# Half of the even layer's gate projections moved beside the delta net, and neighbourhood attention in head pairs

## The edit

NA goes through pairs of heads (two heads of one query tile, then the next tile). The score products of both heads are issued side by side, two items ahead; the bias sum and the context copy of the next item stand before the normalisation of the last; the bias is loaded by query tile; there are four probability buffers in place of three. The first four z tiles are computed within the six double steps of the delta net: seven products after mark 2 of the second direction and nine after mark 3 of the first. Their weight splits and a copy of the results to SBUF go with them. The fifth z tile stands behind the sums of squares of the delta net's norm. The output stage computes the other three, applies silu to the stored four, and keeps the products in the z tiles.

```diff
@@ -1796,12 +1796,12 @@
         with ExitStack() as s1:
             self.vwin = self.sb("na_vwin", [P, 8, 4 * P], F32, s1)
             self.na_bias = self.sbs("na_bias_sb", 2, [P, 4, 8 * NA_SPAN], F32, s1)
-            self.na_probs = Ring(self.sbs("na_probs", 3, [P, S], F32, s1))
+            self.na_probs = Ring(self.sbs("na_probs", 4, [P, S], F32, s1))
             self.na_pT = Ring(self.sbs("na_probs_t", 2, [P, 4, P], F32, s1))
             self.gath = self.sb("na_gather0", [P, 4, 8 * NA_SPAN], F32, s1)
             self.na_stat = Ring(self.sbs("na_stat", 4, [P, 4], F32, s1))
         s_na.close()
-        self.dn = sb("dn_out", [P, 4, S])
+        self.dn, self.z_early = sb("dn_out", [P, 4, S]), sb("e_z", [P, 4, S])
         with ExitStack() as s1:
             sb1 = lambda n, shape: self.sb(n, shape, F32, s1)
             self.dn_q, self.dn_k = sb1("dn_q", [P, 4, S]), sb1("dn_k", [P, 4, S])
@@ -1821,7 +1821,8 @@
                 self.dn_w.append(w)
         with ExitStack() as s1:
             sb1 = lambda n, shape: self.sb(n, shape, F32, s1)
-            self.prod = sb1("e_prod", [P, KT, S])
+            z = sb1("e_z_late", [P, 4, S])
+        self.z = [self.z_early[:, t, :] for t in range(4)] + [z[:, t, :] for t in range(4)]
 
     def modulation_sp(self, sp):
         self.behind_barrier(sp, "attention")
@@ -2130,22 +2131,12 @@
         on = self.ev.on
         self.loads_past(sp, "e_na11")
         self.behind_barrier(sp, "context")
-        for h in range(8):
+        for h, j in self.NA_WORK:
             if h >= 2:
-                sp.wait_ge(*on("na_biased", h - 2, 3))
-            sp.dma(self.na_bias[h % 2][:, :, :], self.dram["na_bias"][h]).then_inc(*self.ev.landed(f"na_bias_in{h % 2}", h))
-
-    def na_steps(self, scores, normalise, values, outputs):
-        work = [(h, j) for h in range(8) for j in range(4)]
-        for n in range(len(work) + 3):
-            if n < len(work):
-                scores(*work[n], n)
-            if 1 <= n <= len(work):
-                normalise(*work[n - 1], n - 1)
-            if 2 <= n <= len(work) + 1:
-                values(*work[n - 2], n - 2)
-            if n >= 3:
-                outputs(*work[n - 3], n - 3)
+                sp.wait_ge(*on("na_biased", h - 2, j))
+            sp.dma(self.na_bias[h % 2][:, j, :], self.dram["na_bias"][h][:, j, :]).then_inc(*self.ev.landed(f"na_bias_in{h % 2}_{j}", h))
+
+    NA_WORK = [(2 * p + e, j) for p in range(4) for j in range(4) for e in range(2)]
 
     def na_pe(self, pe):
         on, done = self.ev.on, self.ev.done
-            q = qT[r, h // 2, j * P:(j + 1) * P]
+        def scores(h, j):
+
+            pe.wait_ge(*on("act_drain", "e_na11"))
+            both = [(g, slice(64 * (g % 2), 64 * (g % 2) + 64), self.psum(pe, ("na_scores", g, j))) for g in (h, h + 1)]
             w0 = NA_START[j]
-            kw = kT[r, h // 2, :].rearrange("p (r c) -> p r c", c=64)[:, :, w0:w0 + NA_SPAN]
-            pe.wait_ge(*on("act_drain", "e_na11"))
-            pe.mm(ap[:, 0:256].rearrange("p (r c) -> p r c", c=NA_SPAN), q, kw)
-            pe.mm(ap[:, 256:512], q, self.na_kc[r, h // 2, :]).then_inc(*done("psum_full", use))
+            for g, r, ap in both:
+                kw = kT[r, h // 2, :].rearrange("p (r c) -> p r c", c=64)[:, :, w0:w0 + NA_SPAN]
+                pe.mm(ap[:, 0:256].rearrange("p (r c) -> p r c", c=NA_SPAN), qT[r, h // 2, j * P:(j + 1) * P], kw)
+            for g, r, ap in both:
+                pe.mm(ap[:, 256:512], qT[r, h // 2, j * P:(j + 1) * P],
+                      self.na_kc[r, h // 2, :]).then_inc(*done("psum_full", ("na_scores", g, j)))
 
         def values(h, j, n):
             pe.wait_ge(*on("na_prob", n))
-            self.tokens_pe(pe, ("na_pt", h, j), self.na_probs.tiles[n % 3], 4)
+            self.tokens_pe(pe, ("na_pt", h, j), self.na_probs.tiles[n % 4], 4)
 
         def outputs(h, j, n):
@@ -2187,35 +2179,54 @@
             else:
                 last.then_inc(*done("na_pt_used", n))
 
-        self.na_steps(scores, lambda *_: None, values, outputs)
+        work = self.NA_WORK
+        scores(*work[0])
+        for n in range(len(work) + 3):
+            if 2 <= n < len(work) + 2:
+                values(*work[n - 2], n - 2)
+            if n % 2 == 0 and n + 2 < len(work):
+                scores(*work[n + 2])
+            if n >= 3:
+                outputs(*work[n - 3], n - 3)
 
     def na_dve(self, v):
         on, done = self.ev.on, self.ev.done
         for t in range(12):
             self.lo_upto(v, f"e_na{t}")
 
-        def scores(h, j, n):
+        def biased(h, j, n):
             use = ("na_scores", h, j)
-            p, s, bt = self.na_probs.tiles[n % 3], self.na_stat.tiles[n % 4], self.na_bias[h % 2]
+            p, bt = self.na_probs.tiles[n % 4], self.na_bias[h % 2]
             v.wait_ge(*on("psum_full", use))
-            v.wait_ge(*on(f"na_bias_in{h % 2}", h))
-            if n >= 3:
-                v.wait_ge(*on("psum_full", ("na_pt", *divmod(n - 3, 4))))
+            v.wait_ge(*on(f"na_bias_in{h % 2}_{j}", h))
+            if n >= 4:
+                v.wait_ge(*on("psum_full", ("na_pt", *self.NA_WORK[n - 4])))
             v.tt(p[:, 0:256], self.bank(use)[:, 0:256], bt[:, j, :], ALU.add).then_inc(*done("na_biased", h, j))
-            v.wait_ge(*on("act_drain", use))
+
+        def maximum(h, j, n):
+            p, s = self.na_probs.tiles[n % 4], self.na_stat.tiles[n % 4]
+            v.wait_ge(*on("act_drain", ("na_scores", h, j)))
             v.wait_ge(*on("na_biased", h, j))
             v.rmax(s[:, 0:1], p[:, :])
             v.settle()
             v.ts(s[:, 1:2], s[:, 0:1], -1.0, None, ALU.mult).then_inc(*done("na_max", n))
 
         def normalise(h, j, n):
-            p, s = self.na_probs.tiles[n % 3], self.na_stat.tiles[n % 4]
+            p, s = self.na_probs.tiles[n % 4], self.na_stat.tiles[n % 4]
             v.wait_ge(*on("na_exp", n))
             v.recip(s[:, 3:4], s[:, 2:3])
             v.settle()
             v.ts(p[:, :], p[:, :], s[:, 3:4], None, ALU.mult).then_inc(*done("na_prob", n))
@@ -2241,11 +2252,13 @@
                 for half in range(2):
                     self.tokens_act(a, ("na_vwin", t - 8, half), 4, self.vwin[:, 4 * half:4 * half + 4, (t - 8) * P:(t - 7) * P])
 
-        def scores(h, j, n):
+        def context_scores(h, j, n):
             use = ("na_scores", h, j)
-            p, s = self.na_probs.tiles[n % 3], self.na_stat.tiles[n % 4]
             a.wait_ge(*on("na_biased", h, j))
-            a.act(p[:, 256:512], self.bank(use)[:, 256:512], ACT.Copy).then_inc(*done("act_drain", use))
+            a.act(self.na_probs.tiles[n % 4][:, 256:512], self.bank(use)[:, 256:512], ACT.Copy).then_inc(*done("act_drain", use))
+
+        def exponents(h, j, n):
+            p, s = self.na_probs.tiles[n % 4], self.na_stat.tiles[n % 4]
             a.wait_ge(*on("na_max", n))
@@ -2265,14 +2278,24 @@
                 a.act(self.na[:, h // 2, :].rearrange("p (r j c) -> p r j c", r=8, j=4),
                       self.banks[1].rearrange("p (j r c) -> p r j c", j=4, r=8), ACT.Copy).then_inc(*done("act_drain", use))
 
-        self.na_steps(scores, lambda *_: None, values, outputs)
+        work = self.NA_WORK
+        context_scores(*work[0], 0)
+        for n in range(len(work) + 3):
+            if n < len(work):
+                exponents(*work[n], n)
+            if n + 1 < len(work):
+                context_scores(*work[n + 1], n + 1)
+            if 2 <= n < len(work) + 2:
+                values(*work[n - 2], n - 2)
+            if n >= 3:
+                outputs(*work[n - 3], n - 3)
 
 
 
     def dn_sp(self, sp):
         self.behind_barrier(sp, "na")
         sp.dma(self.const_tiles["dn_consts"][:, :], self.dram["dn_consts"]).then_inc(*self.ev.landed("dn_consts_in"))
-        self.loads_past(sp, "e_dn11")
+        self.loads_past(sp, f"e_z{self.Z_BESIDE - 1}")
 
     def l2_square_act(self, a, tag, i, tile, n, index):
         on, done = self.ev.on, self.ev.done
@@ -2487,17 +2510,43 @@
                 self.l2_finish_act(a, "q", self.rms, S, 0, 11)
         v_tokens(3)
 
-    def dn_tiles(self, steps):
+
+
+    Z_BESIDE = 4
+    Z_PRODUCTS = {(2, 1): 7, (3, 0): 9}
+    Z_FINISHED = {1: 0, 2: 1, 4: 2, 5: 3}
+    Z_SPLITS = ("e_z0", "e_z0", "e_z1", "e_z2", "e_z2", "e_z3")
+
+    def z_pe(self, pe, t):
+
+        name = f"e_z{t}"
+        ap = self.psum(pe, name, t % 2)
+        hi, lo = self.weights(pe, name)
+        for k in range(KT):
+            pe.mm(ap, hi[:, k, :], self.h_lo[:, k, :], k == 0, False)
+            yield
+            pe.mm(ap, hi[:, k, :], self.h_hi[:, k, :], False, False)
+            yield
+            last = pe.mm(ap, lo[:, k, :], self.h_hi[:, k, :], False, k == KT - 1)
+            if k == KT - 1:
+                last.then_inc(*self.ev.done("psum_full", name))
+                self.used[self.chunk[name]] = name
+            yield
+
+    def dn_tiles(self, steps, beside=lambda n, k, d: None):
+
 
```

(95 more changed lines are left out.)

## The computation

```python
def even_layer(x, ctx, ...):
    hx, gate_x = adaln_in(x, c_lat, norm_g, mod_w, mod_b)
    px = hx @ w_in                     # q, k, v of NA | q, k, v of the delta net | its gates | z
    na_x = neighbourhood_attention(qx, kx, vx, kc, vc, rpb)      # 8 heads of 64
    dn_x, dn_c = bidir_gated_deltanet(...)                       # 4 heads of 128, both directions
    x_new = x + gate_x * ((jnp.concatenate([na_x, dn_x], axis=-1)
                           * jax.nn.silu(px[..., OFF_Z:])) @ w_out)

def neighbourhood_attention(...):       # per head and query
    s = jnp.concatenate([q @ k_window + bias, q @ k_context], axis=-1)
    p = jax.nn.softmax(s, axis=-1)
    return p_win @ v_window + p_ctx @ v_context

def gated_delta_chunked(...):           # per head and chunk of 64, two chunks held in one tile here
    sol = triangular_solve(lmat, rhs, unit_diagonal=True)
    # scan over chunks: v_new = u - w @ s; o = (q e^g) @ s + aqk @ v_new; s = s e^g + k^T @ v_new
```

## Baseline

| | |
|---|---|
| measured | 3356.22 us, median of 3 (3355.68 to 3357.34) |
| profiled execution | 3352.25 us, span 3350.5 us |
| granted TensorE clock, mean | 0.962 |
| busy share: PE, PEld, DVE, ACT, POOL | 92%, 73%, 56%, 34%, 8% |
| chain that ended last | PE 79%, DVE 14%, ACT 5% |
| NA items | 2344.6 to about 2439 us |
| delta net steps | 2574 to 2838 us |
| its norm | 2838 to 2855 us |
| z tiles and output projection | from 2854.67 us |

### Profiler output for the unedited kernel

The page is one execution under the profiler, slowest core; times in us unless marked ns, Lnnn a source line. Parts: engine busy times, 40 slices in busy tenths (PEclk is TensorE's granted clock), DMA queues, the critical chain, the costliest instruction groups (busy, mean ns, idle before and its releaser), DMA issues.

```text
span 3350.5 us, 38563 instructions
## 1 busy us (share of the span) xinstructions
PE 3094.1 (92%) x15794; PEld 2430.3 (73%) x15794; DVE 1865.2 (56%) x2668; ACT 1144.4 (34%) x1733; POOL 254.5 (8%) x241
## 2 busy tenths in 40 slices
PE   7999998999999999999889999979988887989997
PEld 5787776778777578887447888867656776777775
DVE  5545567555554444443666757362645555358874
ACT  4323334333333132223443223243653222333332
POOL 2000100100010100001000000000001343000000
PEclk9999999999999999999889999989998899989998
DMA  3333322332333123232003545332111000333332
GB/s 129 124 103 103 120 88 69 96 116 93 115 111 115 57 88 101 83 105 99 7 13 126 179 167 176 113 121 89 39 59 32 2 2 1 108 106 120 110 106 79
DMA packets 87462, 307.46 MB, mean 92 GB/s; under 512 B 8791, under 2 KB 22615, under 8 KB 85240
## 3 DMA queue, kind: packets, MB, share of 16 engines
q1 hardware_dynamic: 87288, 305.01, 27.4%
HBM read 290.29 MB, written 14.68 MB: 91 GB/s over the span
## 4 chain that ended last, share of the span: by engine, by line
PE 79%; DVE 14%; ACT 5%; issue 2%; POOL 0%; DMA 0%; DVEq 0%; SPq 0%; ACTq 0%; POOLq 0%
PE bank L324 77%; DVE w_lo L333 2%; DVE x_tiles L333 2%; PE bank L327 1%; DVE hy_U L333 1%; ACT w_hi L330 1%; DVE a_hy_root L347 1%; DVE rms L347 0%; DVE hy_T L333 0%; DVE hy_x L341 0%; ACT L330 0%; DVE hy_q_lo L333 0%; DVE a_hy_taps L333 0%; DVE x_tiles L341 0%; DVE tmp L341 0%
## 5 line engine op out<-in xcount | busy, mean ns | idle before, releaser
L324 PE MATMUL bank<-h_lo,w_hi 128*128 128x512 f32 x2504 | 1022.0, 408 | 89.2 <-DVE w_lo L333 60.4
L324 PE MATMUL bank<-h_hi,w_hi 128*128 128x512 f32 x2504 | 1002.7, 400 | 0.0
L324 PE MATMUL bank<-h_hi,w_lo 128*128 128x512 f32 x2504 | 1002.1, 400 | 0.0
L333 DVE TENSOR_TENSOR w_lo<-w_raw,w_hi 128x1024 fp32r<-128x1024 f32 (+1 forms) x426 | 554.3, 1310 | 245.6 <-ACT w_hi L330 237.5
L324 PEld LDWEIGHTS bank<-h_lo,w_hi 128*128 128x128 f32 x2504 | 478.3, 191 | 255.0 <-issue 79.0
L324 PEld LDWEIGHTS bank<-h_hi,w_lo 128*128 128x128 f32 x2504 | 477.7, 191 | 117.4
L324 PEld LDWEIGHTS bank<-h_hi,w_hi 128*128 128x128 f32 x2504 | 478.8, 191 | 113.9 <-issue 3.6
L330 ACT ACTIVATE w_hi<-w_raw 128x1024 fp32r<-128x1024 f32 (+1 forms) x426 | 458.8, 1093 | 217.3 <-PE bank L324 143.2
L333 DVE TENSOR_TENSOR tmp<-bank,rstd 128x512 f32<-128x512 f32 x96 | 66.1, 689 | 311.9 <-PE bank L324 311.9
L333 POOL TENSOR_TENSOR rms<-rms,square 128x512 f32<-128x512 f32 x61 | 84.9, 1391 | 1661.2 <-ACT square L330 1660.5
L341 DVE SCALAR_TENSOR_TENSOR x_tiles<-bank,x_tiles 128x512 f32<-128x512 f32 x64 | 44.1, 690 | 191.8 <-PE bank L324 191.8
(11 more groups left out here) (395 smaller groups left out, 4208.9 us busy)
## 6 DMA issues: line engine op xcount, KB each, us to landing
w_raw<-in_ffn_gate SPq DMA_DIRECT2D x88, 512.0 KB, 4.3
w_raw<-in_ffn_up SPq DMA_DIRECT2D x88, 512.0 KB, 3.6
w_raw<-in_ffn_down SPq DMA_DIRECT2D x64, 704.0 KB, 4.2
w_raw<-in_dft_f SPq DMA_DIRECT2D x24, 512.0 KB, 3.5
w_raw<-in_e_mod SPq DMA_DIRECT2D x24, 512.0 KB, 3.7
w_raw<-in_o_mod SPq DMA_DIRECT2D x24, 512.0 KB, 3.7
w_raw<-in_e_na SPq DMA_DIRECT2D x20, 512.0 KB, 3.4
w_raw<-in_e_dn SPq DMA_DIRECT2D x20, 512.0 KB, 3.5
```

The costliest lines, as they stand in the source:

```text
L324: return self.issue(lambda e: e.matmul(out, lhs, rhs, start=start, stop=stop, **kw))
L333: return self.issue(lambda e: e.tensor_tensor(out, a, b, op))
```

## A guess before measuring

TensorE was taken as the limit nearly everywhere, attention items becoming bound by a VectorE and ScalarE loop; 13 + 22.6 - 2 + 5 - 2, about 37 us off 3356, and perhaps a higher clock, gave 3317 us, range 3300 to 3333.

## Measured

Run time went down by 1.6%.

The changed kernel takes 3301.19 us (3299.71 to 3302.81, 4 runs) against 3355.95 us before (3353.61 to 3357.34): a ratio of 0.9838, 95% interval 0.9821 to 0.9855, so 54.8 us less. The profiled execution has a span of 3299.5 us.

The account below looks back on a forecast made before the run.

Parts of the forecast that it names:

- the overlap of two heads: Neighbourhood attention: score products of a head pair, on different row halves of the array, overlap, saving 0.3 us an item.
- the gate products in the gaps: Delta net double steps: 7 and 9 products fit gaps of 1.65 and 2.13 us; ninety-six leave the later stage, 22.6 us.
- the fifth z tile in the wait for the reciprocal: Delta net's norm: 24 gate products, 5.6 us, go into a wait of 5.37 us and save 5 us.
- the clock in the delta net: Fewer TensorE gaps may keep the clock up; the forecast time is 3317 us after a sum of about 37 off 3356.
- a higher clock: Range allowance towards a faster kernel: 15 us more gain if the clock is higher.
- overshoot: Delta net gaps: 2 us given back from the 22.6 us of products moved out of the later stage.
- Fewer gaps may also keep the clock up: Remark after the sum of about 37 us off 3356, leading to the forecast of 3317 us.
- the order of VectorE and ScalarE: Attention: the new order closes a loop of about 2.1 us; an item falls from 2.66 to about 2.25 us.
- the loop of maximum, negation, exponential and context copy: Attention item: 0.69, 0.15, 0.72 and 0.38 us, about 2.1 us in all, closed by the new order.
- The tail: Norm and output stage: 22.6 us of products moved out, 5 us from the fifth tile, 2 us lost in output.
- The output stage: Less TensorE time is left there to hide activations, splits and weight loads: 2 us lost.
- The other side: Half-clock products overrun delta net gaps (22 us back), attention bound by ScalarE and VectorE (8 us): 3364 us; slower 0.03.

## Afterwards

### Why the prediction came out right, and where its sum was off

The forecast was 3317 us, about 39 us less, in a range of 3300 to 3333; the kernel takes 3301.2, 54.8 us less, 1.2 us inside the lower edge of the range. The direction held, and so did the overlap of two heads, the gate products in the gaps and the fifth z tile in the wait for the reciprocal. The forecast was short by 16 us: the clock in the delta net was put at 2 us, and attention at 13 us with the wrong engine as its limit. That the time still lies in the range is luck in part. The range had 15 us for a higher clock alone; the clock took about 8 us of them more than the forecast gave it, and 7.5 us came from attention, for which it had no room upward.

**Main cause.** Gate products fill time in which TensorE stood still in the delta net, and so add almost no time there; they also keep its clock up: with only the z tiles moved the kernel took 3320.6 us, 34 us less. The score products of two heads run at the same time on the two halves of the array's rows: with only attention changed it took 3334.6 us, 20 us less.

**Gate products hide in the gaps: right.** The forecast put 7 and 9 products of 0.235 us into waits of 1.65 and 2.13 us for VectorE. The waits shrank to 0.37 us each, and the stretch between the two groups of the inversion grew only from 3.71 to 3.80 us. A whole double step with sixteen products more took 44.60 us where it had taken 44.61, so of the 2 us that the forecast gave back for overshoot nothing is seen. With the same products at the head of each double step, where TensorE has no gap, the six steps took 283.3 us in place of 252.3. The forecast took both gaps to be alike in all six double steps; in the first two the second gap is 3.17 us (ahead of the groups at 2587.58 and 2628.12).

**The clock: the term that was nearly left out of the sum.** "Fewer gaps may also keep the clock up" got 2 us. It was worth 10. In the kernel before the clock fell within such a gap, here the second one of the second double step, the one of 3.17 us. Stretches of 2 us there:

```profile
core 0: us, PE busy (x) PEld busy (x) DVE busy (x) ACT busy (x) POOL busy (x), PEclk, DMA share, GB/s
2624.00:2626.00 2.00, 0.68 (x16) 0.54 (x16) 1.94 (x5) 0.38 (x1) 0.00 (x0) 1.00 0.00 0
2626.00:2628.00 2.00, 0.00 (x0) 0.00 (x0) 1.90 (x4) 0.00 (x0) 1.59 (x2) 0.70 0.00 0
2628.00:2630.00 2.00, 1.87 (x35) 1.88 (x36) 0.07 (x1) 0.38 (x1) 2.00 (x4) 0.50 0.00 0
2630.00:2632.00 2.00, 1.85 (x34) 1.66 (x32) 1.69 (x4) 0.00 (x0) 1.53 (x2) 0.50 0.00 0
```

TensorE does nothing from 2626 to 2628, the granted clock drops from 1.00 to 0.50 (2.4 to 1.2 GHz) in that stretch, and the work that follows from 2628 on, the chain of the inversion, runs at half speed: sixteen 64*64 loads take 0.93 us there where they take 0.54 at full clock. The delta net steps spent 42.3 us at half clock before and 11.6 us after, and went from 262.0 to 252.3 us with 96 products more. The kernel before with 96 spare products in the gaps, and nothing else changed, took 3346.1 us in place of 3354.8, and its steps 251.6 us; with the gate products of the change placed outside the gaps the steps spent 42.4 us at half clock. Together they show the empty gaps as the cause, not anything else in the change and not the number of products. The Trainium skill says in "TensorE: Matmul & The Clock Gate", section "What's actually happening", that the throttled state is the default and activity releases it; by that rule, work of no use can pay, and this run agrees, with its 8.7 us.

**Attention: overlap right, its size and the limit off.** The forecast gave 0.3 us an item to the overlap of two heads and expected the order of VectorE and ScalarE to set 2.25 us an item, 13 us in all. The stage lost 20.5 us (90.1 to 69.6), and an item takes 2.14 us at full clock. Two heads now take the 0.75 us that one took, so 0.375 us an item is saved; one stop less for each pair, the 0.33 us behind the score products, gives another 0.16. That makes 17 us. The time at half clock in the stage fell from 10.2 to 3.4 us, which by an estimate is worth half the difference, 3.4 us; the first items of the stage, which run differently in the two kernels, are not taken apart in this account. The new order does little by itself: with each head's scores issued alone and the order kept, the stage took 87.8 us, the item again 2.67 us, and the kernel 3318.9 us. So the step that failed is the one that named the limit: it is TensorE, not the loop of maximum, negation, exponential and context copy on VectorE and ScalarE. TensorE's weight load stopped for only 0.67 us of an item before. The forecast counted 0.33 and 0.17 us of it; the third stop is this one, in the kernel before:

```profile
2380.84 0.41 PEld L324 LDWEIGHTS bank<-na_probs_t,na_vwin 128*64 128x64 f32 x4 [0.17 <-ACT na_probs_t L330]
```

With another order on the other engines the stops of an item are again 0.33, 0.17 and 0.17 us. The profile puts two of the three down to VectorE and ScalarE in this item, but in others it names no engine for stops of the same length (0.33 us at 2361.15, 0.17 us at 2361.74). So they go with a change of the kind of product and are not mainly waits for another engine.

The Trainium skill, in the same page, section "The mechanism" of the part on packing small matmuls, has products on different row groups start about 4 ns apart; the trace has 6 to 7 ns. It also states there that products are never reordered. Here the trace differs: with the two heads' products written one after the other, the second head's first product starts 13 ns after the first head's first, ahead of three earlier ones, and that kernel is as fast (3300.2 us).

**The tail: about right, by two errors.** The forecast was 22.6 + 5 - 2, 25.6 us. From the start of the norm to the first update of x by the output projection, it went from 73.4 us (2836.2 to 2909.6) to 50.1 us (2808.8 to 2858.9), 23.3 us. The fifth z tile brought 6.9 us and not 5: its 5.6 us of products went into the norm, and the time from the norm's start to the next z tile still got 1.3 us shorter (18.5 to 17.2 us), because TensorE's clock no longer falls in the wait for the reciprocal; the mean clock of the norm is 0.94 in place of 0.74. The output stage lost about 6 us and not 2: a stop of 4.44 us, and some 3 us at half clock behind it, in which about seven products take 0.43 us each in place of 0.235, 1.4 us more. With these sizes the sum is 22.6 + 6.9 - 6, 23.5 us. The stop is a chain of three orders: the queue returns x before it loads the weights of the output projection, ScalarE splits these weights before it empties the bank of the fifth z tile, and the seventh z tile waits for that bank. That chain is read from the trace; no run took it apart.

**The other side.** The forecast's way to a slower kernel, 3364 us, was that the added products run at half clock in the gaps and hold up the chain, and that attention becomes bound by the other engines. It had the sign of the clock wrong: products in the gaps are what prevents most of the half clock. (At half clock such a product takes 0.43 us, where the forecast had 0.47.) And attention stayed bound by TensorE.

### What to carry to other kernels

Where TensorE waits in a dependency chain, look at the granted clock behind the gap, and count independent products placed in the gap twice: for the time they no longer take elsewhere, and for the clock of what follows (here 23 us and 10 us). Place matters more than number: the same products at the head of each double step, where TensorE has no gap, cost 30 us. Products that contract over 64 rows belong in pairs on both row halves, with nothing of 128 rows between them, and before a new order of the other engines is credited with a gain, check that they and not TensorE set the period.

### What the runs showed of the hardware that was not expected

- Added work of no use made a kernel faster: 96 spare products, 8.7 us less (ratio 0.9978, interval 0.9968 to 0.9987).
- The two row halves keep their own order: instructions of the second half start 13 ns after the first half's though three instructions of the first stand between them in the program.
- In attention TensorE's weight load stops at each change of the kind of product: 0.33 us behind the score products of 64 rows and mostly 0.17 us at the others, with or without a change from or to 64 rows, and of the same length whether the profile names another engine or none. Pairing saves one stop of 0.33 us a pair. The delta net's change from 64*64 to 128*128 loads shows no such stop, only 0.07 us (2730.86 to 2730.93 in the kernel after).
